# A three-block transformer: the third block's u, c and b projections placed between attention's steps, its down product started ahead of the last activations, and x reloaded to other memory

### What does this kernel compute?

```python
# second block, last steps: x = x + gate * peer(...), then rmsnorm with g_final
def third_block(x, ...):
    h = rmsnorm_3(x, g_mix[l]) * (1.0 + sc1) + sh1
    proj = h @ w_in[l]
    q, k, v, u, c_gate, b_gate = jnp.split(
        proj, [A, 2 * A, 3 * A, 3 * A + C, 3 * A + 2 * C], axis=-1)
    attn = moba_attention(heads(q), heads(k), heads(v), slopes)   # causal, 8 heads
    conv = b_gate * causal_dwconv(c_gate * u, conv_w[l], conv_b[l])
    mixed = jnp.concatenate([rmsnorm_3(attn, g_attn_out[l]),
                             rmsnorm_3(conv, g_conv_out[l])], axis=-1)
    x = x + gt1 * (mixed @ w_out[l])
    h = rmsnorm_3(x, g_ffn[l]) * (1.0 + sc2) + sh2
    up = causal_dwconv(h @ w_up[l], ffn_conv_w[l], ffn_conv_b[l])
    val, gte = jnp.split(up, 2, axis=-1)
    x = x + gt2 * ((jax.nn.silu(gte) * val) @ w_down[l])
    return rmsnorm_3(x, g_final)
```

### What was edited?

Four things are changed.

1. In attention of block 3, after the scores of step i, TensorE works half i of the ucb3 pieces (11 of the 12 halves; the last follows attention). All ucb3 results use bank 7, one after another, and attention's output bank is always 6. ScalarE makes a high half in each step and reads out ug and bg; VectorE makes the low halves, the product c * u and the convolution in the same loop.
2. The two norms of the mixed branches have a buffer each; both mean squares follow the last half, both logarithms and both exponentials stand together.
3. The up results use banks 4 to 7 only, and the down product's sums wait for the former users of banks 0 to 3 alone. VectorE makes the low parts of the activations (act_low) within the up loop, three chunks behind.
4. x is reloaded to the memory of finished score buffers (x_back), in one transfer, issued early in the peer layer's value stage; the residual sums read it there.

```diff
-        restored = [sem(f"x_restored_{i}") for i in range(4)]
+        restored = sem("x_restored")
...
+                m["x_back"] = whole[:, 2 * D:4 * D].rearrange("p (c t) -> p c t", c=DC)
...
+                m["rs_conv3"], m["rs_attn3"] = a.take(T), m["rs"]
...
+            def half_of_ucb(n):
+
+                i, e = divmod(n, 2)
+                ps = bank(f"ucb3:{i}", 7) if e == 0 else bank_of(f"ucb3:{i}")
+
+                begun = []
+
+                def product(e, w, x, c, q):
+                    for j in range(2):
+                        at0 = c % 4 * 256 + j * P
+                        mm = pe.matmul(ps[:, j * T:(j + 1) * T], w[:, at0:at0 + P], x[:, c, :],
+                                       start=(e == 0 and not begun), stop=True, skip_group_check=True)
+                        begun.append(q)
+                    return mm
+
+                half_of_parts(place["ucb3", i] - t0, e, h_high, h_low, product, used.up(f"ucb3:{i}") if e else None)
...
-                    bank(f"O{s}:{tile}", 6 + (tile % 2 if s == 3 else 0))
+                    bank(f"O{s}:{tile}", 6)
...
# TensorE, attention's loop
                     if i < pairs:
                         scores(s, i, E, m)
                         beside(f"attn{s}", i)
+                    if s == 3:
+                        half_of_ucb(i)
                     if 0 <= i - 3 < pairs:
                         values(s, i - 3, E, m)
                     if 0 <= i - 2 < pairs:
...
                 attention(3, 8, E, m)
-                for i in range(6):
-                    columns_of_parts("ucb3", i, h_high, h_low)
-                    if i == 1:
-                        mean_square("attn3", E, m["sq"][:, 0:4, :], 4)
+                half_of_ucb(11)
                 mean_square("conv3", E, m["sq"][:, 4:8, :], 4)
+                mean_square("attn3", E, m["sq"][:, 0:4, :], 4)
...
                 for i in range(FFC):
-                    columns_of_parts("up", i, h_high, h_low, "f3")
-                drain()
+                    columns_of_parts("up", i, h_high, h_low, "f3", 4 + i % 4)
+                for b in range(4):
+                    bank(f"sums:{b}", b)
...
# VectorE, attention's loop
                     if 0 <= i - 1 < pairs:
                         softmax_b(s, i - 1, V, m)
+                    if s == 3:
+                        if i < 10:
+                            low_half(14 + i)
+                        if i in (5, 7):
+                            n = i // 2 - 2
+                            ve.wait_ge(*at(f"ucb3:{2 + n}"))
+                            ve.wait_ge(*at(f"ug:{n}"))
+                            tt(V, m["cx"][:, 2 * n:2 * n + 2, 2:T + 2], halves(bank_of(f"ucb3:{2 + n}")),
+                               m["ug"][:, 2 * n:2 * n + 2, :], ALU.mult, f"free:ucb3:{2 + n}")
+                        if 8 <= i < 11:
+                            wait_own(V)
+                            convolution(V, m, i - 8)
...
# VectorE, residual_sum
-                    if s == 2 and c % 2 == 0:
-                        ve.wait_ge(restored[c // 2], 16)
-                    ve.scalar_tensor_tensor(xT[:, c, :], acc[:, c, :], gate[:, c:c + 1], xT[:, c, :],
+                    if s == 2 and c == 0:
+                        ve.wait_ge(restored, 16)
+                    old = A[2]["x_back"] if s == 2 else xT
+                    ve.scalar_tensor_tensor(xT[:, c, :], acc[:, c, :], gate[:, c:c + 1], old[:, c, :],
                                             ALU.mult, ALU.add).then_inc(*V.up(*names))
...
# VectorE, behind attention
+                wait_own(V)
                 for i in range(2):
...
+                    ve.wait_ge(*at(f"bg:{i}"))
+                    tt(V, m["cv"][:, 2 * i:2 * i + 2, :], m["bg"][:, 2 * i:2 * i + 2, :], m["cv"][:, 2 * i:2 * i + 2, :],
+                       ALU.mult, f"cv:{i}")
                 lows(12)
...
+                for tag, src, gain, at0 in (("attn3", m["oT"], "g_attn", 0), ("conv3", m["cv"], "g_conv", 4)):
+                    ve.wait_ge(*at(f"rs:{tag}"))
+                    for c in range(6):
+                        if c < 4:
+                            k = at0 + c
+                            ve.scalar_tensor_tensor(m["mixed"][:, k, :], src[:, c, :], m["v"][gain][:, c:c + 1],
+                                                    m["rs_" + tag], ALU.mult, ALU.mult).then_inc(*V.up(f"h:mixed3:{k}"))
+                        if c >= 2:
+                            low_parts("mixed3", V, m["mixed"], m["mixed_high"], m["mixed_low"], at0 + c - 2, "high:mixed3")
+                for k in range(13, 16):
+                    lows(k)
...
# VectorE, up loop, and behind it
                     if i >= 1:
                         act(i - 1, V, m)
+                    if i >= 3:
+                        act_low(i - 3)
                 act(FFC - 1, V, m)
...
+                for n in range(FFC - 3, FFC):
                     act_low(n)
                 k0 = place["down", 0] - t0
-                for i in range(FFC // 2):
-                    for n in range(2 * i + 2, 2 * i + 4):
-                        if n < FFC:
-                            act_low(n)
-                    if i + 2 < FFC // 2:
-                        lows(k0 + i + 2)
+                for i in range(FFC // 2 - 2):
+                    lows(k0 + i + 2)
...
# ScalarE, attention's loop
                     if i < pairs:
                         exponentials(s, i, A_, m)
+                    if s == 3:
+                        high_half(14 + i)
+                        if i in (1, 3):
+                            evict(A_, "ucb3", i // 2, m["ug"][:, i - 1:i + 1, :], ACT.Copy, None, f"ug:{i // 2}")
+                        if i == 9:
+                            evict(A_, "ucb3", 4, m["bg"][:, 0:2, :], ACT.Copy, None, "bg:0")
...
# ScalarE, behind attention
                 attention(3, 8, A_, m)
...
+                evict(A_, "ucb3", 5, m["bg"][:, 2:4, :], ACT.Copy, None, "bg:1")
+                squares("conv3", A_, m["cv"], m["sq"][:, 4:8, :], 4, "cv:{}".format)
                 sc.wait_ge(*at("oT3"))
                 squares("attn3", A_, m["oT"], m["sq"][:, 0:4, :], 4, None)
...
+                highs(12)
+                for tag in ("conv3", "attn3"):
+                    sc.wait_ge(*at(f"ms:{tag}"))
+                    act(A_, m["rs_" + tag], bank_of(f"ms:{tag}")[:, 0:T], ACT.Ln, f"free:ms:{tag}", scale=D / (P * 4),
+                        bias=m["v"]["eps"])
+                sc.wait_ge(*A_.now())
+                for tag in ("attn3", "conv3"):
+                    act(A_, m["rs_" + tag], m["rs_" + tag], ACT.Exp, f"rs:{tag}", scale=-0.5)
                 mixed_highs(m, A_, 0)
...
+                mixed_highs(m, A_, 4)
                 highs(13)
...
# GpSimd, value stage of the peer layer
-                gp.wait_ge(*at("peer_y"))
-                for i in range(4):
-                    gp.dma_start(xT[:, 2 * i:2 * i + 2, :], dram["spill"][:, 2 * i:2 * i + 2, :]).then_inc(restored[i], 16)
+                    if q == 4:
+                        gp.dma_start(m["x_back"], dram["spill"]).then_inc(restored, 16)
```

More of the change, by code:

```diff
@@ L659, in natural, with half_of_parts @@
                 return mm
+            def half_of_parts(k, e, high, low, product, last, fresh=None):
+                q = 2 * k + e
+                w_high, w_low = high_halves[:, q % HIGHS, :], half_at(ring_parts, q)
+                pe.wait_ge(spl_h, q + 1)
+                if fresh:
+                    for c in range(4 * e, 4 * e + 4):
+                        pe.wait_ge(*at(f"parts:{fresh}:{c}"))
+                        product(e, w_high, high, c, q)
+                        product(e, w_high, low, c, q)
+                else:
+                    for x in (high, low):
+                        for c in range(4 * e, 4 * e + 4):
+                            product(e, w_high, x, c, q)
+                pe.wait_ge(spl_l, q + 1)
+                for c in range(4 * e, 4 * e + 4):
+                    mm = product(e, w_low, high, c, q)
+                mm.then_inc(*(last if e else (spl_e, 1)))
@@ L661, in parts_of @@
             def parts_of(k, high, low, product, last, fresh=None):
                 for e in range(2):
[L665 to L683, removed]
+                    half_of_parts(k, e, high, low, product, last, fresh)
+            def half_of_ucb(n):
[10 more added lines that the diff above has]
+                half_of_parts(place["ucb3", i] - t0, e, h_high, h_low, product, used.up(f"ucb3:{i}") if e else None)
@@ L684, in columns_of_parts @@
+            def columns_of_parts(tag, i, high, low, fresh=None, b=None):
+                ps = bank(f"{tag}:{i}", b)
                 k = place[tag, i] - t0
@@ L1574, in softmax_b, with convolution @@
                            *([f"P{s}:{p}"] if h else []))
+            def convolution(V, m, k):
+                w = m["v"]["conv_w"]
+                for c in range(4):
+                    if k == 0:
```

(28 more changed lines are left out.)

### What did one profiled run look like?

One profiled execution on the slowest core, in us unless ns is written; L12 is line 12 of the kernel. 1 busy time (PEld: TensorE's weight loads), 2 busy tenths in 40 slices (PEclk: granted clock), 3 DMA queues, 4 the chain that ended last, 5 costly groups with the idle time before them and its releaser, 6 DMA issues.

```text
span 3032.4 us, 55042 instructions
## 1 busy us (share of the span) xinstructions
PE 2849.2 (94%) x21584; PEld 2297.3 (76%) x21584; DVE 1256.9 (41%) x2797; ACT 1075.6 (35%) x1976; POOL 75.0 (2%) x143
## 2 busy tenths in 40 slices
PE   7899989999999999998999999999999999788987
PEld 5678865555555565555768889999999999777987
DVE  1430122212122222223142118886657777555663
ACT  3320022222222222223141024467764444445762
POOL 0000000000000000000000000000000000000000
PEclk9999979999999999999999999999999999879998
DMA  6575369999999999997465446655556666423442
GB/s 244 228 286 181 142 252 420 422 422 422 421 422 422 422 422 422 422 422 323 175 243 223 144 148 226 208 191 174 174 175 227 228 230 228 155 84 139 161 160 97
DMA packets 115102, 796.46 MB, mean 263 GB/s; under 512 B 13728, under 2 KB 13728, under 8 KB 22432
## 3 DMA queue, kind: packets, MB, share of 16 engines
q1 hardware_dynamic: 103536, 753.97, 64.2%
q0 software_dynamic: 11440, 40.71, 3.9%
HBM read 776.54 MB, written 18.09 MB: 262 GB/s over the span
## 4 chain that ended last, share of the span: by engine, by line
PE 82%; DMA 11%; DVE 3%; ACT 3%; issue 1%; POOL 0%; SPq 0%; DVEq 0%; ACTq 0%; POOLq 0%
PE psum L915 14%; PE psum L640 14%; PE psum L1251 12%; PE psum L1222 11%; DMA weight_ring<-in_stream 10%; PE psum L689 7%; PE psum L873 4%; PE psum L656 2%; PE psum L883 2%; PE psum L1349 2%; PE psum L602 2%; PE psum L1241 2%; PE psum L944 1%; PE psum L631 1%; ACT work L2307 1%
## 5 line engine op out<-in xcount | busy, mean ns | idle before, releaser
L915 PE MATMUL psum<-weight_ring,work 128*64 128x256 f32 x3168 | 370.2, 384 | 6.6 <-DMA weight_ring<-in_stream 5.8
L1704 DVE TENSOR_TENSOR work<-psum,work 128x256 f32<-128x256 f32 x132 | 56.2, 426 | 730.2 <-PE psum L894 730.2
L915 PEld LDWEIGHTS psum<-weight_ring,work 128*64 128x64 f32 x3168 | 219.9, 137 | 145.9 <-DMA weight_ring<-in_stream 27.8
L640 PE MATMUL psum<-hT,weight_ring 128*128 128x256 f32 x1216 | 277.2, 391 | 8.4 <-ACT hT L2307 8.4
L1251 PE MATMUL psum<-h_low,v_high 128*128 128x256 f32 x2048 | 268.0, 284 | 4.2 <-ACT v_high L2618 4.1
L640 PEld LDWEIGHTS psum<-hT,weight_ring 128*128 128x128 f32 x1216 | 237.6, 196 | 44.7 <-issue 10.7
L1251 PEld LDWEIGHTS psum<-h_low,v_high 128*128 128x128 f32 x2048 | 256.1, 193 | 4.5 <-issue 4.5
L2618 ACT ACTIVATE v_high<-weight_ring 128x1024 fp32r<-128x1024 f32 x128 | 135.4, 1058 | 193.3 <-PE psum L1251 193.3
L2138 DVE TENSOR_TENSOR ring_parts<-weight_ring,v_high 128x1024 fp32r<-128x1024 f32 x128 | 156.9, 1225 | 101.7 <-ACT v_high L2618 101.7
L1982 DVE TENSOR_TENSOR ring_parts<-weight_ring,peer_parts 128x1024 fp32r<-128x1024 f32 x128 | 156.8, 1225 | 101.2 <-ACT peer_parts L2574 100.9
L2448 ACT ACTIVATE work<-psum 128x256 f32<-128x256 f32 x132 | 51.0, 386 | 330.2 <-PE psum L915 330.2
(11 more groups left out here) (283 smaller groups left out, 4397.7 us busy)
## 6 DMA issues: line engine op xcount, KB each, us to landing
weight_ring<-in_stream SPq DMA_DIRECT2D x587, 1024.0 KB, 7.7
work<-in_stream SPq DMA_DIRECT2D x132, 1024.0 KB, 9.2
peer_scores<-chunkbuf POOLq DMA_DIRECT2D x61, 256.0 KB, 5.4
chunkbuf<-peer_scores POOLq DMA_DIRECT2D x61, 256.0 KB, 2.9
work<-in_rows POOLq DMA_DIRECT2D x1, 1312.0 KB, 17.0
xT<-in_x POOLq DMA_DIRECT2D x1, 1024.0 KB, 10.6
work<-in_ctx POOLq DMA_DIRECT2D x1, 1024.0 KB, 18.9
x_spill<-xT POOLq DMA_DIRECT2D x1, 1024.0 KB, 7.4
```

Of the source, the lines that this page charges most:

```text
L640: mm = pe.matmul(ps[:, j * T:(j + 1) * T], w[:, c, j * P:(j + 1) * P], moving[:, c, :], start=(j == 0 and c == 0), stop=True, skip_group_c ...
L915: mm = pe.matmul(psum[g * SEATS:(g + 1) * SEATS, 4 + i % 2, 0:256], m["xe"][:, 4 * h + c, :], w[:, c, g, :], start=(h == 0 and c == 0), st ...
```

### How fast was the old version?

| what | value |
|---|---|
| time, median of 3 | 3036.48 us |
| the profiled execution, its own time / its span | 3034.27 us / 3032.4 us |
| PE busy, whole span | 2849.2 us (94%) |
| DVE busy / ACT busy | 1256.9 us (41%) / 1075.6 us (35%) |
| mean granted TensorE clock | 0.97 |
| between ucb3 and out3, 2760.7 to 2771.5 us | 10.8 us, PE busy 4.83 |
| up stage, 2805.4 to 2929.7 us | PE busy all 124.3 us, DVE 88.66, ACT 92.01 |
| down stage, 2943.3 to 3008.7 us | PE busy 65.35 of 65.4 us, granted clock 0.96, 22 halves |
| eight residual sums at the kernel's end (L1625) | 3.24 us |
| split of one half in attention: high (ACT L2341) / low (DVE L1467) | mean 1047 ns / 1212 ns |
| pair of exponentials' sums read out (ACT), small scaling (DVE L1430, 128x2) | mean 187 ns / 169 ns |

### What was expected?

Block 3 was taken as bound by TensorE where halves of weights flow, elsewhere by chains through VectorE and ScalarE. Savings 4 + 14 - 1 + 11 + 1, about 29 us, gave 3007 us, range 2999 to 3018.

### Did it help?

The edit saved 1.1% of the run time.

The changed kernel takes 2998.79 us (median of 4 runs, 2995.06 to 3000.22) against 3033.64 us for the kernel before in the same session (median of 4, 3026.39 to 3036.53); the ratio is 0.9887, 95% interval 0.9865 to 0.9908. It is faster by 34.9 us. The profiled execution has a span of 2998.4 us at a mean granted clock of 0.979.

What follows compares the result with a forecast made beforehand.

Steps and rivals of the forecast that it cites:

- the three places where time was to be won: Third block: the return of x, attention, and the gap between up and down, the three gaps the change works on.
- the reload of x: Behind the peer layer: 6.51 us of waiting and 0.89 for two sums give way to eight sums in 3.24; saves 4.2 us.
- attention: Block 3's attention mixed with the six ucb pieces: 54 us in place of 68.6, saving 14.5 us.
- down: Between up and down: four already split halves fill 13.6 us, some 2.7 return; saves 11, and full clock gives 1 back.
- the way through out3: Chain to the first out3 product: 10.8 us becomes some 12, now holding both squares and both roots; minus 1 us.
- some 47 us of TensorE: Attention and the ucb pieces mixed together: TensorE would need some 47 us of work.
- the loop between the engines: Mixed attention: maximum, exponentials, high half, low half in turn; 5.3 us a step with 256 keys, 4.6 with 128.
- the forecast's way to end slower: Mixed stretch: clock stays near 0.56, 47 us become 84, 15 more than now; with stalled down about 3042 us; slower 0.02.
- 1 for the clock: Start of down: a full clock there gives 1 us back.
- the fifth half: Down: it waits until ScalarE is through the last act (13.6) and one more split (1.05), so some 2.7 us return.

### Why was the prediction right in its sum and wrong in its terms?

The forecast was 29 us less, 3007 us, with a range of 2999 to 3018. The direction held, and so did the three places where time was to be won. The measured 2998.79 us lies at the edge of that range, 0.2 us below its low end. That the sum came out is in part luck. By the stages 31.1 us were saved where the terms came to 29.7 (rounded to 29), but the reload of x gave 4.8 us more than its term and the end of the kernel 3.3 that had no term, while attention gave 4.5 less, down 1.4 and the way through out3 0.8. Of the 8 us between 3007 and 2998.79, 2.8 come from the kernel before, which was reckoned at 3036.48 us and had 3033.64 as its median over one run more. 31.4 of the 34.9 us are in the part of the kernel behind the peer layer. The other 2.65 of the two traces' 34 us lie where the work is the same, and the same point moved by 11.5 us between the traces of this study.

**Main cause.** The change takes waits out of TensorE's path in four places and lifts its clock there. With x back before it is needed, 9.0 us go behind the peer layer; with the projections' products between attention's steps, 10.0 in attention (less 1.8 ahead of and in out3); with down started on four banks that are free, 10.6 from up to down; and with the last mean square in another bank, 3.3 at the end. With one part put back at a time, the kernel lost 7.0 us (x reloaded late; 9.1 up to the end of the v projections), 7.9 us (attention and the projections one after the other, as before) and 10.8 us (down started late), all counted in one trace each from the peer layer's last product. By the medians of whole runs it was 8.0, 11.0 and 14.6 us, with runs of one kernel up to some 11 us apart.

**x's return, forecast 4.2 us, measured 9.0.** The forecast had all eight residual sums (3.24 us together) stand between the peer layer and the next step, and this is the step that failed. Squares follow the sums in pairs, so only the first two (0.89 us) are in it; that they looked serial at the kernel's end was the fault of a bank there (below). The wait saved is thus 6.9 us. The rest is clock: behind 8.5 us of idle TensorE the 16 products of the mean square ran at a granted clock of 0.63 and took 5.83 us, now they run at 1.0 and take 3.73. With the late reload alone put back they took 5.61 us at 0.66.

**Attention with the u, c and b projections between its steps (12 halves of weight pieces, 24 products each), forecast 14.5 us, measured 10.0.** The forecast had the work right (some 47 us of TensorE; 48.3 us busy where the clock stayed full) and the loop between the engines right: the low half waits for the high half, that for the exponentials, those for the maximum, and the scores of the next step come behind. With the projections in two banks the stretch took 53.0 us at full clock, beside the forecast of 54, and for most of it its chain ran through that loop: 4.9 us for the first step with 256 keys and 4.1 for the next one with 128, where the forecast had 5.3 and 4.6, and 4.9 us for each of seven steps on average, since some also held a copy or a product. The step that failed is that nothing was reckoned for handing over the bank: all six results share one. A new piece can't start until the last one is read, and the read stands behind the exponentials and a split in ScalarE's order, or behind the maximum and a split in VectorE's. TensorE waited 2.90, 1.83 and 1.70 us ahead of three halves, and two of them ran at a lower clock, 4.63 us instead of 3.06. That made 58.6 us; the second bank took 5.6 of them away. Some 2.2 of these are the clock, which is not the same from trace to trace: in the kernel with x reloaded late the same loop had its waits, 2.89 us the longest, and took 56.4 us at full clock. Moving three of the reads ahead took 3.7 us away and moved the wait to the one read left behind. The clock did not stay near 0.56, the forecast's way to end slower: it was 0.94 on average. The 3042 us given for that way do not come out of its own terms: 15 us more in attention and 1 in the chain behind it, less 4.2 for x, make some 3049 us with nothing won at down and some 3037 with all 12.

The Trainium skill (PSUM — Partial Sum Buffer, Summary: rules for kernel authors) says that what is read from PSUM while matmuls run should lie in another bank than the matmuls' target. This kernel keeps to that by making TensorE wait for the read-out, and the traces show the price: with one bank TensorE stood still for the read-outs that it caught up with (2.90 us the longest), and with two it never waited ahead of a half.

**Between the projections and out3's end, forecast 1 us lost, measured 1.8.** The forecast laid the loss to a longer chain to out3, with both squares and roots in it. The chain stayed as long as it was (10.85 us before, 10.6 after). But in the kernel before, TensorE did the first 24 matmuls of out3 within it, since the attention branch was scaled early; now both branches are ready together, and out3 is whole behind the gap (24.8 us in place of 22.8).

**Down, forecast 12 us (13.6 less 2.7, plus 1 for the clock), measured 10.6.** The step that failed was the reading of the 13.6 us between up and down as idle time. The chain of waits left TensorE one piece before up's end, and the window from there showed 5.50 us of busy TensorE, up's last piece. Idle were 7.9 us; with the late start put back alone they were 7.9 us again. Nothing returned: the fifth half is needed some 12 us after up's end, and ScalarE was through the last activations 8.2 us after it. The clock gave more than the 1 us forecast: down takes 63.04 us instead of 65.36. Three sizes were wrong and nearly cancelled.

**The end of the kernel, not in the forecast, 3.3 us.** The forecast put nothing here. Before, the last mean square fell to one of the four banks that held down's sums, so it waited for all eight residual sums and then ran at a clock of 0.68: 8.7 us from down's last product to its end. The change gives the up results and the projections fixed banks, which shifts the turn of the automatic ones, and this mean square now falls to a free bank: 5.4 us. With that one bank number changed in the kernel before, it took 5.4 us there as well.

### What carries over to other kernels?

Ahead of a forecast, look at what TensorE does inside a window that the chain of waits calls a gap: the chain shows where the end came from, not where the engine was idle. When stages are mixed, price the hand-over of each PSUM bank (the position of its reader in the reader's own queue) beside the sums of busy time, and give the results two banks where columns are left over elsewhere. Where banks are given out in turn, list who gets which before and after: a part that the diff does not touch can gain or lose a wait.

### What did the hardware show?

- A wait of 2 to 3 us can cost a second time, and need not. In the changed kernel's attention waits of 2.90 and 1.83 us were each followed by a half at a lower clock, 4.6 us instead of 3.06, and the one of 1.70 us was not. In the kernel with x reloaded late the same waits, 2.89 and 1.85 us, were followed by full clock. Behind 8.4 to 8.5 us of idle TensorE, ahead of the mean square behind the late reload, the clock was low in all three traces that have them: it took 5.83, 5.61 and 5.63 us in place of 3.73.
- The lower level of the clock: the granted clock was 0.50 from 2700 to 2720 us of the kernel before, 1.2 GHz, and 1.0, 2.4 GHz, in full stretches. The same eight products take 1.12 us or up to 1.91. The Trainium skill (TensorE: Matmul & The Clock Gate, What's actually happening) states the same two clocks of the array, 1.2 and 2.4 GHz.
- The early reload showed no cost of its own: with the 1 MB issued during the value stage of the peer layer that stage ended at 2617.4 to 2628.9 us in five traces, with the late reload at 2620.4 to 2624.7 in three. A cost of a few us would not show in this.
